# A two-layer encoder step on one core: output panels and head transposes moved into the next head's projections

## The edit

The output panels of GLA pairs 0 to 2 are computed between the first and the second projection of the next pair's first head, instead of at the pair's end. The panels of the first retention half are computed between the two projections of the fifth head. The transposes of a retention head inside a half go from behind the seventh granule of the next head's first projection to behind the second granule of its second projection, into the banks `mixed0` and `mixed1`. For this the GLA panels' scratch (`out_tmp`, `out_g`) moves to other parts of `work`, some steps of ScalarE and VectorE change places, and the panels of pair 3, of the second retention half and of the gMLP heads stay as they are. `mid` is a function that computes the four panels.

```diff
-        out_tmp = {"gm": carve(5120, NT, W), "rt": carve(3216, NT, W), "gl": carve(2580, NT, W)}
-        out_g = {"gm": carve(6656, 2, W), "rt": carve(5776, 2, W), "gl": carve(4116, 2, W)}
+        out_tmp = {"gm": carve(5120, NT, W), "rt": carve(3216, NT, W), "gl": carve(276, NT, W)}
+        out_g = {"gm": carve(6656, 2, W), "rt": carve(5776, 2, W), "gl": carve(7444, 2, W)}
...
+            if kind == "rt" and not wide:
+                return OB[q]
             return (T[0], T[1], OB[0], OB[1])[q] if wide else T[q % 2]
...
+            def ret_panels():
+                def one(pn, before):
+                    e["out"]("rt", pn, 16, pn + (R_RT + 18), pn + (A_RT + 9), Y_RT + YB, pn + O_RT, False, before, True)
+                one(0, ("rt", 3, Y_RT + 6, 6))
+                with eng.Fori(1, 4) as pn:
+                    one(pn, None)
...
-            with eng.Fori(0, 2) as ph:
-                ret_head(ph, 0, None)
+            for ph in range(2):
+                if ph == 0:
+                    ret_head(0, 0, None)
+                else:
+                    e["ret"](4, R_RT + 16, A_RT + 8, O_RT + 4, ("rt", 3, Y_RT + 6, 6), ret_panels)
                 with eng.Fori(0, 3) as hh:
                     ret_head(ph, hh + 1, ("rt", ph * 4 + hh, ph * 8 + hh * 2 + Y_RT, hh * 2))
-                out_panels("rt", ph, ("rt", ph * 4 + 3, ph * 8 + (Y_RT + 6), 6))
+            out_panels("rt", 1, ("rt", 7, 8 + (Y_RT + 6), 6))
...
-            with eng.Fori(0, 3) as ph:
-                gla_heads(ph)
-                out_panels("gl", ph, ("gl", ph * 2 + 1, ph * 8 + (Y_GL + 4), 4))
-            gla_heads(3)
+            gla_pair(0, None, None)
+            with eng.Fori(1, 3) as ph:
+                gla_pair(ph, ("gl", ph * 2 - 1, ph * 8 + (Y_GL - 4), 4), lambda: mid_panels(ph))
+            gla_pair(3, ("gl", 5, 2 * 8 + (Y_GL + 4), 4), lambda: mid_panels(3))
```

On ScalarE, in a retention head and in a GLA head:

```diff
-                if before:
-                    turned(before, 0)
-
-                    act.wait_ge(s["pst_out"], before[1] * 16 + 16)
-                split(r + 1, 3)
+                splits(r + 1)
                 for t in range(NT):
                     acc_ready(act, t, ai, r + 1)
                     act.activation(qkr[:, t, :], acc[:, t, :], ACT.Copy).then_inc(acc_out[t], 1)
+                if mid:
+                    turned(before, 0)
+                    mid()
+                    r, ai = r + 4, ai + 4
                 split(r + 2, 0)
                 split(r + 2, 1)
+                if before and not mid:
+                    turned(before, 0)
...
-                act.wait_ge(s["x_added"], oi * NT + LEAD)
                 for sign, dst in ((GATE, qd), (-GATE, kd)):
...
-                split(r + 2, 0)
+                if not mid:
+                    split(r + 2, 0)
                 for n in range(2):
                     level_exp(n)
...
                                ACT.Exp, scale=GATE).then_inc(s["exp_done"], 1)
+                if mid:
+                    mid()
+                    r, ai = r + 4, ai + 4
+                    split(r + 2, 0)
+
+                act.wait_ge(s["x_added"], oi * NT + LEAD)
                 for t in range(NT):
```

On VectorE, in a retention head, behind the rotations (a GLA head runs `mid` behind `splits(r + 1)`):

```diff
-                if before:
+                split(r + 1, 3)
+                if mid:
                     turned(before, 0)
-                split(r + 1, 3)
                 dve.drain()
...
-                splits(r + 2)
+                if mid:
+                    mid()
+                    r, ai = r + 4, ai + 4
+                split(r + 2, 0)
+                if before and not mid:
+                    turned(before, 0)
+                for j in range(1, NSLOT):
+                    split(r + 2, j)
```

On TensorE, in a retention head (a GLA head runs `mid` behind its first `project`, in which the transposes of the head before stand):

```diff
                     project(r, ai, {0: lambda: ret_prompt(before), 1: lambda: ret_piece(before, 0),
                                     2: lambda: ret_piece(before, 1), 3: lambda: ret_piece(before, 2),
-                                    4: lambda: ret_piece(before, 3), 6: lambda: turn_out(before, 0),
-                                    7: lambda: turned(before)})
+                                    4: lambda: ret_piece(before, 3)})
...
+                if mid:
+                    turn_out(before, 0)
+                    mid()
+                    r, ai = r + 4, ai + 4
...
                 def first_turns():
+                    if before and not mid:
+                        turn_out(before, 0)
                     turn(0)
                     turn(1)
+
+                def last_turn():
+                    turn(2)
+                    if before and not mid:
+                        turned(before)
...
-                project(r + 2, ai + 1, {1: first_turns, 2: lambda: turn(2), 5: scores})
+                project(r + 2, ai + 1, {1: first_turns, 2: last_turn, 5: scores})
```

## The program it belongs to

```python
def even_mixer(h, pos, S0, block, w_in, ln_g, w_s, b_s, ret_g, w_out):
    ...
    o, S = run_blocks(retention_block, S0, (q, k, vb), block)
    yb = rms_norm(o.transpose(0, 2, 1, 3), ret_g).reshape(B, L, B_WIDTH) * jax.nn.silu(zb)
    y = jnp.concatenate([ya, yb], axis=-1) @ w_out

def odd_mixer(h, S0, block, w_in, w_gk2, b_gk, gla_g, w_out):
    ...
    gk = jax.nn.log_sigmoid((lr @ w_gk2 + b_gk).astype(jnp.float32)) / GLA_GATE_NORM
    o, S = run_blocks(gla_block, S0, (q, tr(k, C_DK), tr(v, C_DV), tr(gk, C_DK)), block)
    y = rms_norm(o.transpose(0, 2, 1, 3), gla_g).reshape(B, L, C_WIDTH) * jax.nn.silu(z)
    return y @ w_out, S

def trunk(...):
    for l in range(DEPTH):
        h, gate = modulate(x, c, norm_g[l], w_mod[l], b_mod[l])
        ...
        x = x + gate * y
    return rms_norm(x, final_g), ...
```

## The kernel as it stood

| what | value |
|---|---|
| median of three runs | 3006.6 us |
| the profiled execution's own time | 3006.17 us, with a span of 3004.4 us |
| TensorE matmul busy | 2852.5 us (95%) |
| VectorE, ScalarE, GpSimd busy | 50%, 36%, 19% |
| mean granted TensorE clock | 0.981 |
| rounding on ScalarE (L641), one granule | 1057 ns, 733 times |
| low part on VectorE (L926), one granule | 1252 ns, 733 times |
| DMA | 174 GB/s mean |

### Profiler output for the unedited kernel

One profiled execution on the slowest core, in us unless ns is written; L12 is line 12 of the kernel. 1 busy time (PEld: TensorE's weight loads), 2 busy tenths in 40 slices (PEclk: granted clock), 3 DMA queues, 4 the chain that ended last, 5 costly groups with the idle time before them and its releaser, 6 DMA issues. The chain is left out here.

```text
span 3004.4 us, 41963 instructions
## 1 busy us (share of the span) xinstructions
PE 2852.5 (95%) x13344; PEld 2156.8 (72%) x13344; DVE 1514.7 (50%) x2049; ACT 1080.3 (36%) x1433; POOL 556.8 (19%) x669
## 2 busy tenths in 40 slices
PE   6789999999999999999998899999999999999997
PEld 2257777777887777877776477778777877687766
DVE  5775444544445444444445645454545444544544
ACT  5574332433232222222222643324342424233421
POOL 2030003000311112211013302131203111321123
PEclk9899999999999999999999999999999999999999
DMA  8876454645455544554444736544645454555553
GB/s 295 277 245 199 157 172 151 215 155 179 152 172 158 164 157 130 168 157 142 153 150 154 240 111 219 174 156 147 212 138 184 149 189 148 190 174 162 168 176 133
DMA packets 303019, 523.54 MB, mean 174 GB/s; under 512 B 33041, under 2 KB 131473, under 8 KB 301945
## 3 DMA queue, kind: packets, MB, share of 16 engines
q1 hardware_dynamic: 261570, 389.19, 40.3%
q0 software_dynamic: 41280, 132.20, 13.6%
HBM read 460.29 MB, written 60.96 MB: 173 GB/s over the span
## 5 line engine op out<-in xcount | busy, mean ns | idle before, releaser
L926 DVE TENSOR_TENSOR wlo<-raw,whi 128x1024 fp32r<-128x1024 f32 x733 | 907.5, 1252 | 948.6 <-ACT whi L641 940.2
L641 ACT ACTIVATE whi<-raw 128x1024 fp32r<-128x1024 f32 x733 | 769.0, 1057 | 1391.9 <-PE acc L1364 1290.3
L1364 PE MATMUL acc<-whi,hT_hi 128*128 128x512 f32 x2496 | 996.0, 399 | 4.5 <-issue 2.0
L1364 PE MATMUL acc<-whi,hT_lo 128*128 128x512 f32 x2496 | 975.4, 391 | 0.0
L1364 PE MATMUL acc<-wlo,hT_hi 128*128 128x512 f32 x2496 | 974.8, 391 | 0.0
L1364 PEld LDWEIGHTS acc<-whi,hT_hi 128*128 128x128 f32 x2496 | 469.9, 188 | 144.3 <-issue 45.1
L1364 PEld LDWEIGHTS acc<-whi,hT_lo 128*128 128x128 f32 x2496 | 469.9, 188 | 100.7
L1364 PEld LDWEIGHTS acc<-wlo,hT_hi 128*128 128x128 f32 x2496 | 470.6, 189 | 94.3 <-issue 1.0
L1364 PE MATMUL acc<-whi,yT_hi 128*128 128x512 f32 x768 | 306.0, 398 | 5.6 <-DVE yT_lo L1052 4.2
L1364 PE MATMUL acc<-wlo,yT_hi 128*128 128x512 f32 x768 | 303.7, 395 | 0.0
L1364 PE MATMUL acc<-whi,yT_lo 128*128 128x512 f32 x768 | 303.1, 395 | 0.0
(11 more groups left out here) (195 smaller groups left out, 1974.8 us busy)
## 6 DMA issues: line engine op xcount, KB each, us to landing
raw<-in_w_in_e SPq DMA_DIRECT2D x448, 256.0 KB, 3.0
raw<-in_w_mod SPq DMA_DIRECT2D x384, 256.0 KB, 3.6
raw<-in_w_in_o SPq DMA_DIRECT2D x384, 256.0 KB, 3.0
out<-state POOLq DMA_DIRECT2D x96, 512.0 KB, 3.5
raw<-in_w_out_e SPq DMA_DIRECT2D x128, 256.0 KB, 3.4
state<-in_state_gla POOLq DMA_DIRECT2D x64, 512.0 KB, 5.4
raw<-in_w_out_o SPq DMA_DIRECT2D x128, 256.0 KB, 3.6
work<-gate_rows POOLq DMA_DIRECT2D x64, 256.0 KB, 4.5
```

What stands on the lines that cost most here:

```text
L641: act.activation(whi[jj][:, :, :], raw[jj][:, :, :], ACT.Copy).then_inc(s["hi_ready"], 1)
L926: dve.tensor_tensor(wlo[jj][:, :, :], raw[jj][:, :, :], whi[jj][:, :, :].bitcast(F32), ALU.subtract).then_inc(s["lo_ready"], 1)
L1364: return pe.matmul(out, lhsT, rhs, start=start, stop=stop, skip_group_check=True)
```

## Forecast, written ahead of the run

TensorE, 95% busy, was taken to bound the kernel. Gains of 12.6 + 12 + 20 = 45 us, less 4 us for new short waits, gave 3006.6 - 41 = 2966 us, between 2954 and 2981 us.

## Timing with the edit

The edit saved 1.8% of the run time.

| | before | after |
|---|---|---|
| median | 3006.42 us (3004.93 to 3009.78, 4 runs) | 2952.55 us (2947.81 to 2957.55, 4 runs) |
| profiled execution | 3006.17 us, span 3004.4 us | 2957.55 us, span 2956.0 us |
| TensorE matmul busy | 2852.5 us (95%) | 2841.0 us (96%) |
| mean granted clock | 0.981 | 0.982 |

The ratio is 0.9819, with a 95% interval of 0.9801 to 0.9838: 53.9 us less, by the interval 48.7 to 59.8 us. The profiled execution of after is the longest of its four, so the two traces show 48.4 us of it.

What follows compares the result with a forecast made beforehand.

Steps and rivals of the forecast that it cites:

- which waits go and which stay: Of twelve waits for GpSimd's products (38.2 us), six inner retention, one retention-boundary and three GLA-boundary waits go; two stay.
- the clock is part of the price: Lowered TensorE clock loses about 6.4 us of work between the retention halves, and 1.7 us at each moved GLA boundary.
- 4 us taken off for new short waits: At the moved panels, ScalarE's exponentials and VectorE's rotations come first; 4 us was set against the gain.
- the GLA boundaries at 6.6 us each: At three of four GLA boundaries, 4.9 us of waiting and 1.7 us by the clock go: 20 us.
- the six inner retention waits at 2.1 us each: Inside the retention halves, six heads' waits at the transposes go: 6 x 2.1 = 12.6 us.
- the retention boundary at about 12 us: Between the retention halves, idle time of 0.8, 1.2 and 4.0 us and about 6.4 us of clock loss go.

## Review

### Why the prediction had the cause right and the size too small

**The cause.** The kernel became faster, 3006.4 to 2952.6 us, because TensorE no longer waits for GpSimd's products at ten of twelve transposes, and no longer works at a lowered clock at four of these places. Between marks of equal work (the same matmuls found in both traces) the changed stretches became 50.8 us shorter: 14.1 us at the six inner retention heads, 14.2 us at the boundary of the retention halves, 22.5 us at three GLA boundaries. With the changed kernel's transposes of the GLA pairs brought forward by one granule, and nothing else altered, the kernel took 2970.9 us, and waits at the same three places (3.8 us each) were back, with a clock of 0.74 to 0.83 behind them. That is the shown cause for the GLA part. For the two retention parts, putting back the transposes of the six inner heads alone (2967.8 us) or the first half's panels alone (2966.9 us) brought back the waits, and with them 14.1 and 13.6 us between the marks. At the retention boundary GpSimd's products were only 2.9 us of the 6.0 us of idle time; the rest were three short waits for VectorE, and these went too.

**Right: which waits go and which stay.** The prediction counted six waits inside the retention halves, one retention boundary and three GLA boundaries as gone, and one of each boundary as staying. After, two waits of 7.7 us in all are left, at just those two places. At the GLA boundaries this was partly luck. The prediction reckoned with a whole projection between a pair's last products and the panels, but the transposes, which are what waits, stand behind the third granule of that projection, and in the new kernel the products end only 0.1 to 0.6 us before TensorE comes to them. A lead one granule shorter brought the waits back. (The prediction also put the inner retention transposes behind the first granule of the next projection; they stand behind the second, and no wait is left there.)

**Right: the clock is part of the price.** In stretches of 10 us, TensorE's granted clock fell to between 0.70 and 0.83 at the retention boundary and at the three GLA boundaries, and it is 1.00 at these places now. The two levels, 1.2 and 2.4 GHz, show directly where the transposes were brought forward: six of them right behind a wait of 3.5 us took 1.54 us, and six a granule later 0.82 us. The Trainium skill (TensorE: Matmul & The Clock Gate, "Part 1: The HAM clock gate") says the same of the mechanism, that an idle array falls back to 1.2 GHz and that activity releases the throttle; the traces here agree, by those 1.54 and 0.82 us.

**Missed: the clock is not lost behind the long waits alone.** The prediction put the clock's loss behind the idle time at the transposes. At the retention boundary two of its three low stretches (0.83 each) lie ahead of that wait, where TensorE was busy for 9.2 and 8.9 us of 10. Both times the clock fell right behind eight small state matmuls that had waited 0.8 us for VectorE. The first of the two, in the trace of before (start us, duration us, idle before and releaser):

```profile
1151.40 1.78 PE L1364 MATMUL turn<-work 32*128 32x256 f32 x8 [0.82 <-DVE state L1155]
```

The granted clock was 1.00 up to about 1153.5 us and 0.50 from there to about 1156.9 us. After the change the same eight matmuls stand between a projection's granules and take 1.14 us, at a clock that stays at 1.00. Behind the inner heads' waits of 2.1 us it stayed at 1.00 too. So the length of a wait alone does not tell here whether the clock falls; whether the short waits or the row of small matmuls lowered it stays open.

**Wrong: 4 us taken off for new short waits.** The prediction took 4 us from its sum because ScalarE and VectorE might be late at the moved panels. No such wait came, and this was the largest single error against the time. ScalarE does a head's exponentials ahead of the moved GLA panels' roundings, and VectorE the rotations ahead of the retention panels, but neither was late once: from 850 to 1500 us and from 1700 to 2850 us the trace after has no wait of TensorE. The lead of three granules is about 12 us by the timeline of before (18 matmuls at 0.23 us each), and it sufficed.

**Mis-sized: the GLA boundaries at 6.6 us each.** The clock behind a wait of 4.9 us was priced at 1.7 us by one boundary, the first, where it stood at 0.83 for one stretch of 10 us. In the kernel before, the second and the third had 0.84 and 0.82, and 0.71 and 0.95, in two successive stretches each, and the three waits were 4.9, 5.1 and 4.9 us. The three measure 22.5 us together, 7.5 us each, instead of 20 us. By the transposes of the values (`vc`) in a pair's last head and in the next pair's first head (for the first boundary at 1877.20 and 2071.84 us before, at 1851.61 and 2039.08 us after) they cost 7.2, 7.8 and 7.5 us. So some 0.5 us is missing even at the first, 0.16 us of it by the estimate in the next paragraph; the rest was not traced.

**Mis-sized: the six inner retention waits at 2.1 us each.** They cost 2.36 us between marks (82.13 against 79.77 us from head to head, 14.1 us for six instead of 12.6). A part of the rest is in how idle time is read: it begins at the modelled end of the last matmul, 0.39 us after its start, while in a full pipeline the next one starts after 0.23 us. By estimate that makes 0.16 us that a listed wait leaves out; the other 0.1 us was not traced.

**Mis-sized: the retention boundary at about 12 us.** It measures 14.2 us. The prediction added the idle time (6.0 us) and the clock of three stretches (6.4 us). The clock was still 0.96 in the next one (0.4 us), and the two groups of eight state matmuls took 1.78 us each instead of 1.14 us while the clock was still at 1.00 (1.3 us), which counts neither as idle time nor as lost clock. By estimate, these terms give 14.1 us.

**The remainder.** The terms of the sum were 45 us and measure 50.8 us; less the 4 us the forecast was 41 us. The other 3 us to the timed 53.9 us are within the spread of the runs and could not be foreseen from one trace: the first 210 us, which the change doesn't touch, took between 207.5 and 211.9 us in six traces, and four runs of the new kernel span 10 us.

### What to carry to other kernels

Price a wait of TensorE by the distance between two marks of equal work, not by the wait's own length: a wait of 2.1 us that left the clock at 1.00 cost 2.36 us here, and one of 5 us cost 7.5 us with the clock that it took along. When a result passes through VectorE and GpSimd before TensorE can use it, put independent matmuls between, and count them against the chain: here the products end some 13 us after the projection, two granules (8.2 us) fell short by 4.9 us, and three granules and the gate matmuls just met them. The slot is only just long enough: in the new kernel GpSimd's products of the first moved pair end at 1947.37 us and the transposes start at 1947.95 us, as the next section shows, and with one granule less the kernel took 18 us more.

### What was not expected of the hardware

The margin behind the GLA part of the gain is 0.6 us or less. In the trace of after, GpSimd's three products at the first moved pair, from its timeline:

```profile
1941.53 5.84 POOL L503 TENSOR_TENSOR work<-work 128x512 f32<-128x512 f32 x3 [2.19 <-DVE work L1390]
```

They end at 1941.53 + 5.84 = 1947.37 us, 1.95 us for each. In the trace of before, the 36 products of this size took 1.69 us in the mean, and the three at this boundary 5.51 us. At the second moved pair they end at 2257.46 us and the transposes start at 2257.59 us, at the third at 2567.09 and 2567.30 us. So the waits vanished with a margin of 0.1 to 0.6 us; by estimate, products slower by a tenth (0.6 us for the three) would bring some of the waits back.
